# Half chunk loads, recurrent pieces put singly among weight products, chunk sums on two banks, 128-column sample reads and a later second group in a hybrid decoder step

## The chip, the cores and the metric

The kernel runs on one core of a Trainium2 chip. The metric is the device time of one execution in microseconds (us); less is better. TensorE is called PE in the rows, VectorE DVE, ScalarE ACT, GpSimd POOL and SyncE (which issues most transfers) SP. A group of instructions is named by its line, as L1695.

## What is computed

One inference step of a two-layer decoder trunk of width 1024 on 256 prompt tokens and 8 sample tokens (264 columns in all). Layer 0 is a gated linear recurrence (HGRN2) with 8 heads and a dense feed-forward block; layer 1 is a short convolution and a feed-forward block with 8 experts of which each token uses 2. The recurrence, which the change is about, is in the reference:

```python
def step(S, xs):                       # one chunk of 32 prompt tokens
    qc, kc, vc, Gc = xs
    g_last = Gc[:, -1]
    q_in = qc * jnp.exp(Gc)
    k_in = kc * jnp.exp(-Gc)
    A = jnp.where(mask, jnp.einsum('bthk,bshk->bhts', q_in, k_in), 0.0)
    o = jnp.einsum('bhts,bshv->bthv', A, vc) + jnp.einsum('bthk,bhkv->bthv', q_in, S)
    k_dec = kc * jnp.exp(g_last[:, None] - Gc)
    S = jnp.exp(g_last)[..., None] * S + jnp.einsum('bshk,bshv->bhkv', k_dec, vc)
    return S, o
...
S = jnp.exp(lft)[..., None] * S + kt[..., None] * vt[..., None, :]   # one sample token
o = jnp.einsum('bhk,bhkv->bhv', qt, S)
```

Its inputs come from a projection `xn @ w_in` (1024 to 4096), and its output, normalised per head and gated, goes through `w_out`.

## The kernel before

**Weights.** Every weight is float32 and is read once, in chunks of 2 MB. SP loads a chunk into one of three slots (`raw`). ScalarE copies each half of it (a "piece", 128 x 2048) to a rounded high part `whi` (L540 in the first layers, L736 and L800 in loops), VectorE subtracts to get the low part `wlo` (L933, L937, counted by `lo_done`), and TensorE makes three products per tile: L1608 to L1610 (L1994 to L1996 and L2040 in the experts). Three piece buffers exist before the experts, six there. A chunk is loaded when both pieces that were in its slot have a low part. SP takes its transfers strictly in the order in which they are written, and so do all engines take their instructions: the order of work is written out by hand for each engine, with semaphores between them.

**The recurrent layer.** Chunks 0 to 7 are the projection; 8 and 9 are `w_out`; chunk 10 is the first of the dense block. Each projected chunk is evacuated and scaled by VectorE (`scale_in`, L1016), which frees its four PSUM banks. There are two sets of four banks; chunks 5, 6 and 7 all use the second set, and each waits until the one before is evacuated. Heads go in two groups of four. For a group, VectorE makes the forget gate (`forget`, L1027 and after), a product scan (`products`, L1042), two reciprocals (`inverses`, L1048) and the scaled keys and queries (`keys_queries`, L1055 to L1060). TensorE turns keys and values (`turn_kv`, L1680), makes the scores (L1654), the sum of each 32-token chunk (`keys_values`, L1695), and turns padded rows of the samples (`turn_pads`, L1664). VectorE chains the chunk sums to states U (`states`, L1105), masks the scores (`mask_scores`, L1071) and takes low parts of the padded rows (`pad_low`, L1090). Then TensorE reads out within chunks (L1705) and across (L1714).

**Samples.** For each head the old states of the 8 samples are loaded into one of four slots, in the order of SP's list (`in_state`, `out_state`: a slot is loaded again after the state in it was read and stored). `outer` (L1729) makes the products of keys and values of four samples in bank 2; VectorE adds them to four states (L1126); the next `outer` waits for this (`state_b`), as it uses the same bank; `read_state` (L1738) reads the eight new states with matmuls of 32 columns of which one counts. `head_sums` (L1746) and `spread` (L1755) make the per-head norm, `normal_gate` and `low_out` (L1143 to L1153) the gated output, whose low part xl `out_half` waits for.

## Time and profile before

| | |
|---|---|
| median of 3 runs | 1640.7 us (1638.61 to 1641.03) |
| the profiled execution | 1638.8 us, span 1637.0 us |
| busy TensorE, VectorE, ScalarE | 1545.8, 1242.4, 930.5 us |
| moved by DMA | 484.47 MB, mean 296 GB/s |
| granted TensorE clock, mean of the span | 0.967 |

The profile is one execution. Clock 1.00 is 2.4 GHz, and it is granted at that or at 1.2 GHz, so a mean between says how the two are mixed. The projection starts at 21 us; the recurrence fills the time to 234 us; the second output product, the dense block, the convolution and the experts (660 to 1606 us) follow. In a timeline row, a bracket shows the idle time before the instruction and what ended it. A float32 matmul counts as two.

### The profile page before, as it was taken

Reading aid. Unit: us, or ns where it says so; the run is one execution under the profiler, and the core shown is the slowest. Engines: PE = TensorE matmul, PEld = TensorE weight load, DVE = VectorE, ACT = ScalarE, POOL = GpSimd, SP = SyncE. Lnnn points to the kernel's source line nnn. Section 1 sums busy time; section 2 is a strip of 40 time slices with the busy share of each in tenths; the row PEclk is TensorE's granted clock in tenths of the full one; section 3 lists DMA queues with packets and bytes.
Section 4 is the critical chain, followed back from the end, with each engine's and each line's share of the span. In section 5 each row is a group of like instructions: output and inputs, shape, how many; then the busy total and the mean of one; then the engine's idle time right before and its main releaser. Section 6 shows DMA issues by size and latency. Waiting matters only on the chain.

```text
span 1637.0 us, 22605 instructions
## 1 busy us (share of the span) xinstructions
PE 1545.8 (94%) x8766; PEld 1351.2 (83%) x8767; DVE 1242.4 (76%) x928; ACT 930.5 (57%) x653; POOL 42.1 (3%) x55
## 2 busy tenths in 40 slices
PE   6999978999998997999999999999999999999992
PEld 6999878999998996878878878888888888878882
DVE  5884647556657747888888888888988888878983
ACT  4432215343333335767677767767767777667671
POOL 1001100000000002000000000000000000000001
PEclk9998779999998998999999999999999999999996
DMA  7454146788854445999999999999999999999972
GB/s 251 160 173 145 49 159 253 261 318 300 306 189 148 175 156 226 380 370 357 382 362 382 372 360 367 373 371 364 397 381 357 379 385 367 363 370 377 384 279 93
DMA packets 208601, 484.47 MB, mean 296 GB/s; under 512 B 5498, under 2 KB 23002, under 8 KB 205484
## 3 DMA queue, kind: packets, MB, share of 16 engines
q1 hardware_dynamic: 204744, 473.66, 79.0%
q10 hardware_dynamic: 2532, 5.84, 0.9%
q0 software_dynamic: 1280, 4.33, 0.7%
q8 instruction: 33, 0.54, 0.1%
q14 instruction: 12, 0.10, 0.0%
HBM read 446.45 MB, written 37.40 MB: 296 GB/s over the span
## 4 chain that ended last, share of the span: by engine, by line
PE 63%; DMA 15%; DVE 12%; issue 5%; ACT 4%; DVEq 0%; ACTq 0%; POOL 0%; SPq 0%; POOLq 0%
DMA raw<-in_moe_w 14%; PE Q L2040 11%; PE Q L1608 8%; PE Q L1609 8%; PE Q L1610 8%; PE Q L1996 7%; PE Q L1994 7%; PE Q L1995 7%; DVE wlo L937 3%; ACT whi L800 3%; DVE wlo L933 2%; PE Q L1714 1%; PE Q L1738 1%; PE Q L2025 1%; DVE sr L971 1%
## 5 line engine op out<-in xcount | busy, mean ns | idle before, releaser
L937 DVE TENSOR_TENSOR wlo<-raw,whi 128x2048 fp32r<-128x2048 f32 x372 | 845.1, 2288 | 200.3 <-ACT whi L800 135.3
L800 ACT ACTIVATE whi<-raw 128x2048 fp32r<-128x2048 f32 x336 | 634.9, 1916 | 266.4 <-DMA raw<-in_moe_w 232.8
L1994 PE MATMUL Q<-whi,xgh 128*128 128x512 f32 x896 | 357.3, 399 | 3.0 <-issue 2.4
L1996 PE MATMUL Q<-whi,xgl 128*128 128x512 f32 x896 | 353.7, 395 | 0.0
L1995 PE MATMUL Q<-wlo,xgh 128*128 128x512 f32 x896 | 352.7, 394 | 0.0
L1608 PE MATMUL Q<-xh,whi 128*128 128x264 f32 x1024 | 299.9, 293 | 24.6 <-DVE xl L1153 7.5
L1609 PE MATMUL Q<-xl,whi 128*128 128x264 f32 x1024 | 297.1, 290 | 0.0
L1610 PE MATMUL Q<-xh,wlo 128*128 128x264 f32 x1024 | 295.5, 289 | 0.0
L1608 PEld LDWEIGHTS Q<-xh,whi 128*128 128x128 f32 x1024 | 199.2, 195 | 27.7 <-issue 23.4
L1994 PEld LDWEIGHTS Q<-whi,xgh 128*128 128x128 f32 x896 | 169.0, 189 | 41.0 <-issue 5.2
L1996 PEld LDWEIGHTS Q<-whi,xgl 128*128 128x128 f32 x896 | 168.9, 188 | 37.6
L1609 PEld LDWEIGHTS Q<-xl,whi 128*128 128x128 f32 x1024 | 199.2, 195 | 0.5
L1995 PEld LDWEIGHTS Q<-wlo,xgh 128*128 128x128 f32 x896 | 169.2, 189 | 36.6
L1610 PEld LDWEIGHTS Q<-xh,wlo 128*128 128x128 f32 x1024 | 198.6, 194 | 0.0
L2040 PE MATMUL Q<-whi,hth 128*128 128x512 f32 x448 | 177.3, 396 | 5.7 <-DVE htl L1526 5.7
L2040 PE MATMUL Q<-whi,htl 128*128 128x512 f32 x448 | 176.6, 394 | 0.0
L2040 PE MATMUL Q<-wlo,hth 128*128 128x512 f32 x448 | 176.0, 393 | 0.0
L540 ACT ACTIVATE whi<-raw 128x2048 fp32r<-128x2048 f32 x42 | 79.7, 1908 | 81.0 <-PE Q L1610 78.8
L736 ACT ACTIVATE whi<-raw 128x2048 fp32r<-128x2048 f32 x36 | 68.8, 1911 | 90.2 <-PE Q L1610 90.2
L933 DVE TENSOR_TENSOR wlo<-raw,whi 128x2048 fp32r<-128x2048 f32 x42 | 95.8, 2291 | 20.9 <-ACT whi L540 19.2
L2040 PEld LDWEIGHTS Q<-whi,hth 128*128 128x128 f32 x448 | 84.3, 188 | 28.6 <-DVE wlo L937 6.7
L2040 PEld LDWEIGHTS Q<-whi,htl 128*128 128x128 f32 x448 | 84.2, 188 | 18.6
(234 smaller groups left out, 1235.5 us busy)
## 6 DMA issues: line engine op xcount, KB each, us to landing
raw<-in_moe_w SPq DMA_DIRECT2D x168, 2048.0 KB, 9.9
raw<-in_ffn_w SPq DMA_DIRECT2D x21, 2048.0 KB, 8.9
raw<-in_hgrn_w_in SPq DMA_DIRECT2D x8, 2048.0 KB, 8.4
xg_rows<-zeros SPq DMA_DIRECT2D x6, 2048.0 KB, 13.2
y_rows<-zeros SPq DMA_DIRECT2D x6, 2048.0 KB, 13.4
raw<-in_conv_w_in SPq DMA_DIRECT2D x6, 2048.0 KB, 8.6
st<-in_state_hgrn SPq DMA_DIRECT2D x8, 512.0 KB, 4.1
raw<-in_hgrn_w_out SPq DMA_DIRECT2D x2, 2048.0 KB, 7.8
```

What stands on the lines that cost most here:

```text
L540: a.activation(rows_of(whi[:, buf, :], 4), raw_piece(p, slot, half), ACT.Copy).then_inc(hi_done, 1)
L736: a.activation(whi[:, base % SPLIT, :], raw[:, n % RAW, PW * (base % 2):PW * (base % 2 + 1)], ACT.Copy).then_inc(hi_done, 1)
L800: a.activation(bufs(q)[0], raw[:, n % RAW, PW * (q % 2):PW * (q % 2 + 1)], ACT.Copy).then_inc(hi_done, 1)
L933: v.tensor_tensor(rows_of(low, 4), raw_piece(p, slot, half), rows_of(high, 4).bitcast(F32), ALU.subtract).then_inc(lo_done, 1)
L937: v.tensor_tensor(low, raw[:, slot, PW * half:PW * (half + 1)], high.bitcast(F32), ALU.subtract).then_inc(lo_done, 1)
L1608: t_.matmul(out, w[wslice], xhi, start=start, stop=False, **kw)
L1609: t_.matmul(out, w[wslice], xlo, start=False, stop=False, **kw)
L1610: return t_.matmul(out, lo[wslice], xhi, start=False, stop=stop, **kw)
L1994: t_.matmul(out, xgh[:, kt, :], high[:, w], start=(kt == 0), stop=False)
L1995: t_.matmul(out, xgh[:, kt, :], low[:, w], start=False, stop=False)
L1996: mm = t_.matmul(out, xgl[:, kt, :], high[:, w], start=False, stop=(kt == DT - 1))
L2040: mm = t_.matmul(out, lhs[:, f, :], rhs[:, w], start=(begin and f == 0 and lhs is hth and rhs is high), stop=(last and f == 3 and lhs is h ...
```

## The change

Five things. A chunk is loaded by two transfers of 1 MB, one for each piece, each with its own semaphore and each waiting only for its own piece of the slot. The first group's pieces of TensorE, which stood in blocks after products, are put one by one between quarters of weight halves (chunks 4 to 7), and some of the second group's likewise (chunk 7 and `w_out`). Chunk sums use two banks in turn and not four; the scores and pads use the other two of the same set, so that the second group no longer has a set of its own for these (`at1`). `read_state` writes 128 columns for 32. VectorE makes the second group's gates after the first group's states, and each head's new states in two halves with other work between.

```diff
-    RD = 32
+    RD = 128
...
-        uses += ["rec0@0", "in5@1", "in6@1", "in7@1", "rec1@0", "spread0@1", "at1@1", "out00@1", "out01@1",
+        uses += ["rec0@0", "in5@1", "in6@1", "in7@1", "rec1@0", "spread0@1", "out00@1", "out01@1",
...
-                if not isinstance(n, int) or n >= RAW:
-                    sp.wait_ge(lo_done, n * 2 - (2 * RAW - 2))
                 k, w = src.shape[1], src.shape[2]
                 dst = raw[:, slot, :].rearrange("p (k w) -> p k w", k=k)
-                sp.dma_start(dst, src).then_inc(raw_loaded[slot], 16)
+                for half in range(2):
+                    if not isinstance(n, int) or n >= RAW:
+                        sp.wait_ge(lo_done, n * 2 - (2 * RAW - 1 - half))
+                    ks = slice(k // 2 * half, k // 2 * (half + 1))
+                    sp.dma_start(dst[:, ks, :], src[:, ks, :]).then_inc(raw_loaded[slot][half], 16)
...
-            in_state(4)
...
             in_state(3)
+            in_state(4)
             out_state(sp, 2)
             in_state(6)
             out_state(sp, 3)
+            in_state(7)
             in_state(5)
-            in_state(7)
             for h in range(4, DT):
...
             split_to(11)
+            keys_values_rows(0)
+            split_to(12)
+            first_state(0)
+            split_to(13)
+            gate_fn(4)
+            split_to(14)
+            pad_high(0)
+            split_to(15)
+            last_state(0)
             decays(1)
-            split_to(12)
-            gate_fn(4)
-            pad_high(0)
-            split_to(14)
-            keys_values_rows(0)
-            first_state(0)
             split_to(17)
+            heads_out(0)
             gate_fn(6)
-            last_state(0)
-            split_to(18)
-            heads_out(0)
             samples_out(0)
             squares_o(0)
+            split_to(18)
             root_o(0)
-            split_to(19)
             keys_values_rows(1)
             first_state(1)
...
+            def sample_half(u):
+
+                h, j = u // 2, u % 2
+                if j == 0:
+                    dve.wait_ge(sem(f"state_in{SLOT_OF[h]}"), 16 * NTH_IN[h])
+                dve.wait_ge(sem("outer_mm"), u + 1)
...
             keys_queries(0)
             scale_in(3)
-            split_to(10)
-            forget(1)
             split_to(11)
-            products(1)
+            scale_in(4)
+            states(0, 1, 2)
+            mask_scores(0)
             split_to(12)
-            scale_in(4)
-            mask_scores(0)
+            states(0, 2, 4)
+            split_to(13)
+            states(0, 4, 5)
             pad_low(0)
-            inverses(1, 0)
-            split_to(13)
-            inverses(1, 1)
+            states(0, 5, 7)
             split_to(14)
             scale_in(5)
-            states(0, 1, 4)
+            states(0, 7, 8)
+            forget(1)
             split_to(15)
-            states(0, 4, 6)
+            sample_half(0)
+            sample_half(1)
+            products(1)
+            sample_half(2)
+            inverses(1, 0)
+            sample_half(3)
+            split_to(16)
+            sample_half(4)
+            inverses(1, 1)
+            sample_half(5)
+            sample_half(6)
             keys_queries(1)
-            states(0, 6, 8)
             scale_in(6)
-            split_to(16)
+            sample_half(7)
+            split_to(17)
             pads(1)
-            for h in range(4):
-                sample_state(h)
-                if h < 2:
-                    split_to(17 + h)
+            split_to(18)
             inverse_o(0)
             scale_in(7)
             split_to(19)
+            mask_scores(1)
+            states(1, 1, 2)
             normal_gate(0)
-            states(1, 1, 4)
-            mask_scores(1)
             pad_low(1)
+            states(1, 2, 4)
             low_out(0)
             states(1, 4, 8)
-            sample_state(4)
-            sample_state(5)
+            for u in range(8, 13):
+                sample_half(u)
...
 
                 pe.wait_ge(sem("padded"), 2 * g + 2)
+                pe.wait_ge(sem("amask_ready"), g + 1)
...
-                    if c >= 4:
-                        pe.wait_ge(sem("u_ready"), 4 * (g * NC + c - 3))
+                    if c >= 2:
+                        pe.wait_ge(sem("u_ready"), 4 * (g * NC + c - 1))
                     for h in range(4):
-                        mm = t_.matmul(rec(g)[:, c % 4, P * h:P * (h + 1)], ktok[s, b, h, :], vtok[s, b, h, :],
+                        mm = t_.matmul(rec(g)[:, c % 2, P * h:P * (h + 1)], ktok[s, b, h, :], vtok[s, b, h, :],
...
-                if u % 8 == 0:
-                    pe.wait_ge(sem("u_ready"), 4 * (g + 1) * NC)
-                else:
+                if u % 8:
                     pe.wait_ge(sem("state_b"), 4 * u)
...
-            for c in range(5):
+            for c in range(4):
                 project(C_IN + c, f"in{c}", *(("xl_mix0", "mix0") if c == 0 else (None,)))
             pe.wait_ge(sem("ones_made"), 5)
-            before_quad(pe, "rec0")
+            in_half(4, 0)
+            turn_kv(0)
+            in_half(4, 1, lambda i: keys_values(0, 0, 1) if i == 2 else None)
             scores(0)
+            keys_values(0, 1, 2)
+            in_half(5, 0, lambda i: keys_values(0, 2 + i, 3 + i))
             turn_pads(0)
-            in_half(5, 0)
-            turn_kv(0)
-            in_half(5, 1)
-            keys_values(0, 0, 4)
-            in_half(6, 0, lambda i: keys_values(0, 3 + i, 4 + i) if i else None)
-            in_half(6, 1, lambda i: keys_values(0, 6 + i, 7 + i) if i < 2 else None)
-            in_half(7, 0, lambda i: outer(i))
+            in_half(5, 1, lambda i: keys_values(0, 5 + i, 6 + i))
+
+            def g0_first(i):
+                if i == 2:
+                    read_state(0)
+                outer(i)
+
+            def g0_second(i):
+                if i == 0:
+                    readout_across(0, 2)
+                    read_state(1)
+                    outer(4)
+                elif i == 1:
+                    readout_across(0, 3)
+                    outer(5)
+                    readout_across(0, 4)
+                else:
+                    read_state(2)
+                    outer(6)
+                    readout_across(0, 5)
+
+            in_half(6, 0, g0_first)
             readout_within(0)
-            read_state(0)
             readout_across(0, 1)
             outer(3)
-            readout_across(0, 2)
-            readout_across(0, 3)
-            read_state(1)
-            outer(4)
-            readout_across(0, 4)
-            readout_across(0, 5)
-            outer(5)
+            in_half(6, 1, g0_second)
             readout_across(0, 6)
+            outer(7)
             readout_across(0, 7)
-            outer(6)
-
-            def rest_of_samples(i):
+            in_half(7, 0, lambda i: read_state(3) if i == 0 else None)
+            head_sums(0)
+
+            def g1_second(i):
                 if i == 0:
-                    read_state(2)
-                    outer(7)
+                    turn_kv(1)
                 elif i == 2:
-                    read_state(3)
-
-            in_half(7, 1, rest_of_samples)
-            head_sums(0)
-            turn_kv(1)
+                    scores(1)
+
+            in_half(7, 1, g1_second)
+            keys_values(1, 0, 2)
+            turn_pads(1)
             spread(0)
-            keys_values(1, 0, 4)
-            before_quad(pe, "at1")
-            scores(1)
-            turn_pads(1)
-            keys_values(1, 4, 8)
-            out_half(0, 0)
+            keys_values(1, 2, 4)
+            out_half(0, 0, lambda i: keys_values(1, 4 + i, 5 + i))
+            keys_values(1, 7, 8)
+            outer(8)
             readout_within(1)
-            outer(8)
+            outer(9)
             readout_across(1, 1)
+            read_state(4)
+            outer(10)
             readout_across(1, 2)
-            outer(9)
             readout_across(1, 3)
+            outer(11)
             readout_across(1, 4)
-            outer(10)
-            read_state(4)
+            read_state(5)
+            outer(12)
             readout_across(1, 5)
-            outer(11)
-            readout_across(1, 6)
-            readout_across(1, 7)
-            outer(12)
-            read_state(5)
 
             def last_samples(i):
-                outer(13 + i)
-                if i == 1:
+                if i == 0:
+                    outer(13)
+                    readout_across(1, 6)
+                elif i == 1:
                     read_state(6)
+                    outer(14)
+                else:
+                    readout_across(1, 7)
+                    outer(15)
 
             out_half(0, 1, last_samples)
             read_state(7)
```

`split_to(p)` makes the high (ScalarE) or low part (VectorE) of all pieces below p. The helper names `rows_of`, `raw_piece` and `lo_out` go, since the halves of all chunks now lie apart.

On VectorE, at the end of the first group's chunk states: U is the chain of chunk states, st a slot of sample states, z a projected chunk, pa the scan. Before:

```order
L1105 SCALAR_TENSOR_TENSOR U<-U,plast,Q 128x128 x8
L1112 TENSOR_SCALAR U<-U,plast 128x128 x4
L1016 TENSOR_TENSOR z<-Q,rstd 128x1056
L933 TENSOR_TENSOR wlo<-raw,whi 128x2048
L1081 COPY kpad_94<-kk 128x12x8
L1081 COPY vpad_95<-z 128x12x8
L1126 SCALAR_TENSOR_TENSOR st_85<-st_85,z,Q 128x128 x8
L933 TENSOR_TENSOR wlo<-raw,whi 128x2048
L1126 SCALAR_TENSOR_TENSOR st_86<-st_86,z,Q 128x128 x8
L933 TENSOR_TENSOR wlo<-raw,whi 128x2048
L1126 SCALAR_TENSOR_TENSOR st_85<-st_85,z,Q 128x128 x8
```

And now:

```order
L930 TENSOR_TENSOR wlo<-raw,whi 128x2048
L1009 TENSOR_TENSOR z<-Q,rstd 128x1056
L1095 SCALAR_TENSOR_TENSOR U<-U,plast,Q 128x128 x4
L1102 TENSOR_SCALAR U<-U,plast 128x128 x4
L1020 TENSOR_SCALAR z<-z,lbs 128x264 x4
L1023 TENSOR_SCALAR kk<-z 128x1056
L1026 COPY pb<-z 128x4x9
L930 TENSOR_TENSOR wlo<-raw,whi 128x2048
L1116 SCALAR_TENSOR_TENSOR st_85<-st_85,z,Q 128x128 x8
L1033 MEMSET pa 128x4x9
L1035 SCALAR_TENSOR_TENSOR pa<-pa,pb 128x1056
L1037 COPY plast<-pa 128x32
```

The forget gate of the second group (z, kk, pb) and a low part now stand between the last U and the first sample states, and the scan behind them.

On TensorE, between the last product of chunk 7 (ahead of these rows now; before, ahead of the head sums) and the first output product. Before:

```order
L1746 MATMUL Q<-z,blk 128x264 x4
L1680 MATMUL Q<-ident,z 128x128 x8
L1680 MATMUL Q<-ident,pb 128x128 x8
L1755 MATMUL Q<-rs,row_84 128x264 x4
L1695 MATMUL Q<-vtok,ktok 128x128 x16
L1654 MATMUL Q<-z,pb 128x128 x8
L1664 MATMUL Q<-ident,kpad_94 96x128 x4
L1664 MATMUL Q<-ident,vpad_95 96x128 x4
L1695 MATMUL Q<-vtok,ktok 128x128 x16
L1608 MATMUL Q<-xh,whi 128x264
```

And now:

```order
L1692 MATMUL Q<-vtok,ktok 128x128 x8
L1665 MATMUL Q<-ident,kpad_94 96x128 x4
L1665 MATMUL Q<-ident,vpad_95 96x128 x4
L1750 MATMUL Q<-rs,row_84 128x264 x4
L1692 MATMUL Q<-vtok,ktok 128x128 x8
L1607 MATMUL Q<-xh,whi 128x264
L1608 MATMUL Q<-xl,whi 128x264
```

Head sums, turning and scores have moved up among products of chunk 7; half of the chunk sums has moved down among the output's products.

On VectorE at the same place, from the reciprocal of the head norm to xl; amask are the masked scores. Before:

```order
L1137 RECIPROCAL rs<-rs 128x264
L1016 TENSOR_TENSOR z<-Q,rstd 128x1056
L933 TENSOR_TENSOR wlo<-raw,whi 128x2048
L1143 TENSOR_TENSOR xn<-xn,Q 128x1056
L1147 SCALAR_TENSOR_TENSOR z<-xn,vecs,z 128x264 x4
L1105 SCALAR_TENSOR_TENSOR U<-U,plast,Q 128x128 x12
L1071 TENSOR_TENSOR amask<-Q,causal 128x1024
L1090 TENSOR_TENSOR ks_96<-Q,ks_96 32x512
L1090 TENSOR_TENSOR vs_97<-Q,vs_97 32x512
L1153 TENSOR_TENSOR xl<-z,xh 128x1056
```

And now:

```order
L1128 RECIPROCAL rs<-rs 128x264
L1009 TENSOR_TENSOR z<-Q,rstd 128x1056
L930 TENSOR_TENSOR wlo<-raw,whi 128x2048
L1064 TENSOR_TENSOR amask<-Q,causal 128x1024
L1095 SCALAR_TENSOR_TENSOR U<-U,plast,Q 128x128 x4
L1134 TENSOR_TENSOR xn<-xn,Q 128x1056
L1138 SCALAR_TENSOR_TENSOR z<-xn,vecs,z 128x264 x4
L1083 TENSOR_TENSOR ks_96<-Q,ks_96 32x512
L1083 TENSOR_TENSOR vs_97<-Q,vs_97 32x512
L1095 SCALAR_TENSOR_TENSOR U<-U,plast,Q 128x128 x8
L1144 TENSOR_TENSOR xl<-z,xh 128x1056
```

The mask has moved ahead of the gated output (xn, z), and the low parts of the pads (ks, vs) with eight U ahead of xl.

## Rows read from the trace of the kernel before

**Rows 1.** Busy time in stretches: span; PE, PEld, DVE, ACT, POOL; clock; DMA share; GB/s.

```profile
104.00:162.00 58.00, 55.27 (x401) 53.05 (x401) 33.61 (x75) 11.32 (x10) 7.91 (x6) 0.88 0.42 138
182.00:234.00 52.00, 41.99 (x256) 39.70 (x256) 25.28 (x63) 8.48 (x9) 7.33 (x7) 0.73 0.27 86
234.08:248.10 14.02, 14.02 (x96) 14.00 (x96) 5.38 (x7) 3.23 (x4) 1.78 (x1) 0.82 0.77 276
260.00:489.00 229.00, 228.88 (x1870) 228.67 (x1868) 137.72 (x79) 89.03 (x56) 0.00 (x0) 0.99 0.77 279
660.00:1606.00 946.00, 939.76 (x4204) 764.42 (x4203) 803.49 (x443) 671.81 (x447) 0.00 (x0) 1.00 0.98 365
```

**Rows 2.** Timeline of PE: start, us, line, operation; a chunk sum between weight products.

```profile
109.78 0.28 PE L1610 MATMUL Q<-xh,wlo 128*128 128x264 f32 x1
109.99 1.15 PE L1695 MATMUL Q<-vtok,ktok 32*128 32x128 f32 x8
111.07 0.39 PE L1608 MATMUL Q<-xh,whi 128*128 128x264 f32 x1
```

**Rows 3.** Timeline of PE: scores, turned rows, readouts, state read, outer product.

```profile
84.11 1.95 PE L1654 MATMUL Q<-z,pb 128*128 128x128 f32 x16
...
97.32 1.04 PE L1680 MATMUL Q<-ident,pb 128*128 128x128 f32 x8
...
133.56 1.95 PE L1705 MATMUL Q<-amask,vtok 128*128 128x128 f32 x16
135.34 1.87 PE L1738 MATMUL Q<-z,st 128*128 128x32 f32 x16
137.05 1.06 PE L1714 MATMUL Q<-z,U 128*128 128x32 f32 x8
137.94 0.51 PE L1729 MATMUL Q<-vbd,ks 96*128 96x512 f32 x1
138.28 0.98 PE L1714 MATMUL Q<-z,U 128*128 128x32 f32 x8
```

**Rows 4.** Timeline of DVE: the operations that the change moves.

```profile
57.26 3.45 DVE L1048 RECIPROCAL pb<-pa 128x528 f32<-128x528 f32 x1
...
70.38 1.25 DVE L1055 TENSOR_TENSOR pb<-kk,pb 128x1056 f32<-128x1056 f32 x1
...
74.29 1.26 DVE L1016 TENSOR_TENSOR z<-Q,rstd 128x1056 f32<-128x1056 f32 x1 [0.15 <-DVE z L1060]
...
78.00 1.40 DVE L1027 TENSOR_SCALAR z<-z,lbs 128x264 f32<-128x264 f32 x4
...
82.68 2.36 DVE L1042 TENSOR_TENSOR_SCAN pa<-pa,pb 128x1056 f32<-128x1056 f32 x1
...
131.80 2.29 DVE L933 TENSOR_TENSOR wlo<-raw,whi 128x2048 fp32r<-128x2048 f32 x1
...
144.44 1.12 DVE L1126 SCALAR_TENSOR_TENSOR st<-st,z,Q 128x128 f32<-128x128 f32 x4 [2.39 <-DMA st<-in_state_hgrn]
```

**Rows 5.** Timeline of SP: the store of the first sample state.

```profile
137.29 0.39 SPq L281 DMA_DIRECT2D out<-st  x1
```

**Rows 6.** DMA issues of the page: count, size, median us from issue to landing.

```profile
raw<-in_moe_w SPq DMA_DIRECT2D x168, 2048.0 KB, 9.9
...
st<-in_state_hgrn SPq DMA_DIRECT2D x8, 512.0 KB, 4.1
...
raw<-in_hgrn_w_out SPq DMA_DIRECT2D x2, 2048.0 KB, 7.8
```

**Rows 7.** Costliest groups of the page: the high part of a weight piece.

```profile
L540 ACT ACTIVATE whi<-raw 128x2048 fp32r<-128x2048 f32 x42 | 79.7, 1908 | 81.0 <-PE Q L1610 78.8
```

**Rows 8.** Waits in the expert stage: total us, times, longest.

```profile
ACT whi L800 <- DMA raw<-in_moe_w: 226.9, 139, 5.0
```

**Rows 9.** Waits of PE in the recurrent stage.

```profile
PE Q L1608 <- DVE xl L1153: 7.5, 2, 5.8
...
PE Q L1608 <- DVE wlo L933: 2.1, 2, 1.5
```

More of the change, by code:

```diff
@@ L271, in let_go @@
             return quad_free(name)
-        raw_loaded = [sem(f"raw_loaded{i}") for i in range(RAW)]
+        raw_loaded = [[sem(f"raw_loaded{i}_{half}") for half in range(2)] for i in range(RAW)]
         hi_done, lo_done, used = sem("hi_done"), sem("lo_done"), sem("pieces_used")
@@ L617, in pad_high @@
                 act.wait_ge(sem("ts_turned"), g + 1)
-                q = quad("at1" if g else "rec0")
+                q = quad(f"rec{g}")
                 for tile, bank in ((ks[g], 2), (vs[g], 3)):
@@ L797, in hi_m @@
                         loads, free = loads + reg, free + reg * 6
-                    act.wait_ge(raw_loaded[n % RAW], loads * 16)
+                    act.wait_ge(raw_loaded[n % RAW][q % 2], loads * 16)
                     act.wait_ge(used, free)
@@ L930, in then @@
                 dve.wait_ge(sem("dve_chain"), chained[0])
-            def lo_out(p, slot, half, high, low):
-                v.tensor_tensor(rows_of(low, 4), raw_piece(p, slot, half),
-                                rows_of(high, 4).bitcast(F32), ALU.subtract).then_inc(lo_done, 1)
             def lo_ins(slot, half, high, low):
@@ L1227, in _ @@
             add_out(0, 0)
-            sample_state(6)
             split_to(20)
-            sample_state(7)
+            for u in range(13, 16):
+                sample_half(u)
             add_out(0, 1)
```

77 lines of the change are left out of this document (32 added, 45 removed).

## Prediction

> **What bounds the kernel now.** I read the busy time by stretch first. From 260 us on TensorE hardly stops: 228.9 of 229 us in the dense layer, 939.8 of 946 us in the expert stage [rows 1]. Only about 6 us of the expert stage are waits, although ScalarE waits there 227 us for weights [rows 8]; the pieces are split far enough ahead. The stretch that has room is the recurrent layer from 104 to 234 us. There TensorE is idle 10 of the 52 us after 182, and the granted clock is 0.88 in one stretch and 0.73 in the other, so it stands for a part of them at 1.2 GHz instead of 2.4 [rows 1]. The share lost is 58 x 0.12 = 7 us and 52 x 0.27 = 14 us, part of it inside waits. The longest waits of weight products there end with xl (VectorE's low part of the gated output) [rows 9].
>
> **Prices.** At full clock the dense layer does 1870 products in 228.9 us, 0.122 us each [rows 1]: 1.46 us for a quarter of a weight half (12), 5.85 us for a half (48). A chunk sum put singly between products takes 1.08 us to the next product, which itself comes late by 0.1: 1.2 us [rows 2]. Scores, like the readout within, 1.8 us (133.56 to 135.34); turned keys and values 1.7 (twice the row of 8), turned pads 0.95 (I take half of the scores' price, 8 against 16); a state read 1.7, one chunk's readout across 0.9, an outer product 0.3 [rows 3]. VectorE: a reciprocal 3.45, keys and queries with their waits 3.9 (70.38 to 74.29), evacuation of a projection 1.26 and 0.25 until its banks are free, forget gate 2.3 (78.00 to 80.28), scan and its neighbours 2.7, a low part 2.29, four states 1.12 [rows 4]. A high part on ScalarE takes 1.9 [rows 7].
>
> **Wide state reads.** 128 columns for 32 in 64 matmuls. Eight matmuls with 32 columns take 1.71 us and eight with 128 (scores) 1.8 [rows 3]: some 0.1 per read, 0.7 in all, hidden or not. The trace does not show what the wider reads do to the clock; I come to that below.
>
> **Up to the end of chunk 5.** Turning keys and values after the first half of chunk 4 fills the wait of 1.5 us for a low part [rows 9]: the scores, behind chunk 4, start at 84.1 now [rows 3], so its second half at 78.2 and that wait at 76.7. I turn from 76.6 to 78.3. Then half of chunk 4 with one sum to 85.3; scores and a sum 87.9; half of chunk 5 with three sums 97.4; pads 98.3; the other half with three sums 107.8. U, mask and low parts are on time in this walk, since VectorE no longer has the second group's gates here. The two banks make a sum wait for U two chunks back; with four products of 1.46 us between sums that U (1.15) is done. Before, chunk 5 ended where the stretch from 104 begins [rows 1], with 7.5 us of sums still to come, so some 4 us are gained.
>
> **Stall A.** Chunk 6 starts when chunk 5 is evacuated, 109.4. The first outer product goes in after a quarter, and the second, two quarters in, at 112.6, waits for the first four new states, since both use bank 2. VectorE has in front of these: evacuation 1.5, the last U 1.15, four scalings 0.9, the second group's forget gate 2.3, a low part 2.3, then the states 1.15. They end at 117.2. TensorE loses 4.6 us; chunk 6's first half ends at 122.5 (with the first state read), the readout within and the third outer product at 125.5.
>
> **Stall B.** On VectorE follow the scan 2.7, four states, one reciprocal 3.45, four states and only then the low part 15, done at 129.5. SP's queue holds the second half of the first dense chunk, which waits for just that piece, ahead of the store of state 0; the load of state 2 waits for that store. Store and load took from 137.29 to 144.44 before [rows 4, 5], 7.15 us; so state 2 is there at 137, or at 139.6 if the half chunk ahead of it in the queue takes its 2.5 us. I take 138.5. TensorE stands from 132.3 until 139.7: 7.4 us. The fifth half of states is ahead of everything else of VectorE, so the second reciprocal, keys and queries come after it too: a wait of 2.0 before the third state read and of 1.9 before chunk 7, whose banks chunk 6 still holds. Chunk 7 with head sums, turning and scores inside ends at 171.9. Before it ended at 162, where that stretch ends, without these 5.6 us: 4 us lost by here.
>
> **Stalls C and D.** Scores of group 1 are masked after piece 18's low part. Its high part waits for chunk 7's end and stands behind the copy of the first chunk sum: 0.6 + 1.9 + 2.3 + 1.4 from the first sum at 172.7 give 178.9; TensorE has 1.4 us of sums: it waits 5.6. Then the pads and the spread 1.7 (180.6) and two sums to 182.0. Chunk out needs xl, and on VectorE come gate product 1.5, gates 1.7, pads' low parts 1.45, eight U 2.3, xl 1.25: 188.8. TensorE waits 6.8. Before, the output product started at 182, where the next stretch begins [rows 1].
>
> The reordered state loads of group 1 are issued by 180 and needed after 200: nothing.
>
> **From there to the second output product.** 5.85 x 2 for products, 4.4 sums, 1.8 within, 2.4 outer, 6.3 across, 7 reads, 2.8 head sums and spread make 36.4 us of work; the waits are the last U 1.0, states 2, the banks 1.9 and the norm's tail, some 10 us, which is left as it is. That is 51 us, to 240 us. Before it was 52 (182 to 234, with the low clock). So at full clock throughout: **+6 us**.
>
> **The clock.** After the wait of 5.8 us ahead of 234.08 the next 14.0 us of products had a clock of 0.82 [rows 1, 9]: 2.5 us lost. The after kernel has four stalls of 4.6 to 7.4 us. Bounds: nothing lost (below nothing is excluded, as the walk is already at full clock), or as much as before in these stretches, 7 + 14 = 21 us. By the nearest row, four times 2.3: **+9**. The wide reads and the interleaving work against it, the stalls for it.
>
> **Half loads.** Two issues per chunk instead of one, and the first half waits for one low part less. A lone load of 0.5 MB lands after 4.1 us and one of 2 MB after 7.8 [rows 6]: 3.7 us for 1.57 MB, 425 GB/s, behind 2.9 us that do not shrink. ScalarE so gets each first half some 2.5 us sooner. In the dense layer TensorE has no wait to give back. In the experts it has 6.2 [rows 1], plus about 2 at their start: bounds 0 and -8, I take **-4**. The loss side: a chunk is consumed each 946/168 = 5.63 us and lands 9.9 after its issue [rows 1, 6], so the next one is always under way and the 2.9 us are covered; at 425 GB/s 2 MB take 4.9, so splitting costs nothing until it adds 0.7 us of transfer per chunk, and 17 us for each 0.1 beyond.
>
> The Trainium skill ("DMA: Bandwidth & Descriptors", section "Anatomy of one DMA — SWDGE (gpsimd) path") speaks against halving: it states a fixed cost of about 2.0 us per DMA plus bytes at 436 GB/s, with half of the efficiency lost at about 860 KB. If nothing overlapped, two halves would by it take 8.8 us a chunk, an estimate, and the expert stage some 530 us longer. The rows on size agree in form (2.9 us and 425 GB/s), and those on landing (9.9 us against 5.63 a chunk) show that in this kernel transfers do overlap.
>
> **Sum.** The profiled execution took 1638.8 us (span 1637.0), 2 below the median of the runs, 1640.7. 1638.8 + 6 + 9 - 4 = **1650**.
>
> **Rivals.** (1) *The clock stays up* (not slower): wide reads and products around every piece keep it at its upper level in all of the stage. Then +6 at full clock, -2.5 for the products behind 234, -4: 1638. For it: the sums put singly at 107 to 120 lie in the stretch with 0.88, the blocks without products in that with 0.73. Against: the stalls. It decides if the clock from chunk 7 to the second output product is over 0.95; with all 8 us of the experts' waits back it is 1634, faster. (2) *Half transfers run slower* in the experts, where the queue is near full: at 0.1 us a chunk beyond the 0.7, 1650 + 4 + 17 = 1671. Against: four fifths of the queue's rate suffice. (3) *State 2 is not late*, or other waits that I add one after the other overlap: without stall B and its two followers (11 us) it is 1639, no change. (4) *Half loads do nothing* because all is hidden: 1654, within the main case.
>
> **Chances.** Main case 1643 to 1661: 0.60. Rival 1: 0.17, half of it faster. Rival 3, or stalls shorter still: 0.17, some two thirds faster. Rival 2: 0.06. About 0.2%, 3.3 us, is what this measurement can tell from no change. Faster: 0.08 + 0.11 = 0.20; same 0.14; slower 0.66. Range 1633 to 1661.
>
> **What would show it.** In the trace of the changed kernel: an outer product waiting 4 to 5 us for states in chunk 6; one waiting 6 to 9 us, with VectorE waiting for the load of a state; 5 to 6 us before the turned pads of group 1 (mask) and 6 to 8 before the first output product (xl); the second output product at 245 to 253 instead of 234; the clock there under 0.9; expert stage 2 to 6 us shorter. I am wrong if the stalls are not there, or if the expert stage changes by more than 10 us.

## The result: slower by 1.2%, by two terms of the wrong size

The changed kernel takes 1661.05 us (median of 4 runs, 1657.29 to 1661.14) where the kernel before took 1640.77 (4 runs); the ratio is 1.0119, with a 95% interval of 1.0103 to 1.0136. The forecast was 1650 with a range of 1633 to 1661, so the sign was right and the time lies at the upper end, a little outside. The profiled execution of the changed kernel took 1661.1 us (span 1659.3).

First the stretch that ends with the second output product. Each row gives the stretch and its length, TensorE's busy time with the number of instructions, the granted clock, the DMA share and GB/s. Both kernels do the same work from 70 us to that product. Kernel before:

```profile
core 0: us, PE busy (x), PEclk, DMA share, GB/s
70.00:234.05 164.05, 143.61 (x1009) 0.84 0.37 119
680.00:1600.00 920.00, 915.17 (x4094) 1.00 0.99 367
```

And the changed one, with some stretches inside:

```profile
109.00:162.00 53.00, 33.57 (x225) 0.77 0.36 105
...
202.00:208.00 6.00, 5.75 (x24) 0.50 0.00 0
208.00:214.00 6.00, 6.00 (x26) 0.50 0.00 0
214.00:220.00 6.00, 6.00 (x27) 0.51 0.00 0
...
70.00:266.85 196.85, 152.22 (x1013) 0.80 0.33 99
...
680.00:1600.00 920.00, 919.86 (x4131) 1.00 1.02 377
```

The second output product starts 32.8 us later, at 266.89 instead of 234.08. TensorE's idle time in the stretch grew from 164.05 - 143.61 = 20.4 to 44.6 us, by 24.2; its busy time grew by 8.6. Part of the busy time is the low clock: adding up, for each microsecond, TensorE's busy time times what the granted clock lacks to 1.00 gives 23.0 us lost before and 26.7 after. So the lower clock makes 3.7 of the 8.6; the other 4.9 are there at full clock too and fit the chunk sums put singly (1.2 us each, where a block of four takes 2.8) and the wider reads. From 202 to 220, in the output product with single chunk sums, TensorE stands at 1.2 GHz and is idle only for the first quarter of a microsecond; a sum there takes 2.07 us instead of the 1.15 of [rows 2].

The waits of the recurrent stage (engine and line, what was waited for, us in total, times, longest; DVEq is a signal in VectorE's queue), and the places of the four long ones on TensorE:

```profile
PE Q L1724 <- DVE st L1116: 15.8, 2, 10.7
...
DVE st L1116 <- DMA st<-in_state_hgrn: 12.2, 1, 12.2
PE Q L1607 <- DVE xl L1144: 11.4, 2, 5.8
PE Q L1665 <- DVEq L1068: 5.6, 1, 5.6
PE Q L1607 <- DVEq L1011: 3.9, 2, 2.3
```

```profile
119.20 0.77 PE L1724 MATMUL Q<-vbd,ks 96*128 96x512 f32 x1 [5.16 <-DVE st L1116]
...
147.17 0.77 PE L1724 MATMUL Q<-vbd,ks 96*128 96x512 f32 x1 [10.65 <-DVE st L1116]
...
190.83 1.06 PE L1665 MATMUL Q<-ident,kpad 128*96 128x128 f32 x4 [5.60 <-DVEq L1068]
...
202.25 0.56 PE L1607 MATMUL Q<-xh,whi 128*128 128x264 f32 x1 [5.59 <-DVE xl L1144]
...
266.89 0.56 PE L1607 MATMUL Q<-xh,whi 128*128 128x264 f32 x1 [5.76 <-DVE xl L1144]
```

These are stalls A to D of the forecast, at their places; [rows 9] had only the wait for xl of 5.8 us, the last of these rows, among the long ones. Behind the second stands state 2. SyncE's queue shows why it is late: the second half of dense chunk 10 goes first, the store of state 0 behind it holds the queue until 141.38, and only then the load of state 2 is issued. On VectorE, low part 15, for which that half chunk waits, ends at 131.44 + 2.29 = 133.73, and the first use of state 2 follows at 145.90.

```profile
133.76 0.37 SPq L317 DMA_DIRECT2D raw<-in_ffn_w  x1
134.23 0.45 SPq L272 DMA_DIRECT2D out<-st  x1
141.38 0.37 SPq L353 DMA_DIRECT2D st<-in_state_hgrn  x1
```

```profile
131.44 2.29 DVE L930 TENSOR_TENSOR wlo<-raw,whi 128x2048 fp32r<-128x2048 f32 x1
145.90 1.12 DVE L1116 SCALAR_TENSOR_TENSOR st<-st,z,Q 128x128 f32<-128x128 f32 x4 [12.16 <-DMA st<-in_state_hgrn]
```

In the experts ScalarE hardly waits for weights any more (10.5 us instead of the 226.9 of [rows 8]), and 1 MB lands after 7.6 us where 2 MB took 9.9 [rows 6]. The wait, and the row of DMA issues:

```profile
ACT whi L797 <- DMA raw<-in_moe_w: 10.5, 13, 1.9
```

```profile
raw<-in_moe_w SPq DMA_DIRECT2D x323, 1024.0 KB, 7.6
```

From the experts' first product to the last it is 975.1 us before (634.05 to 1609.1) and 964.7 after (666.50 to 1631.2): 10.4 gained. So +32.8 and -10.4 make 22.4; the two profiled executions are 22.3 apart.

### The profile page after: what moved, and what is told of

It reads as the page before. It is cut to its first block, busy times and chain, and to the rows that moved or that the text cites. A ratio compares the mean times of both kernels' runs of the same rounds, so it can differ in the third digit from the quotient of the medians.

```text
span 1659.3 us, 23297 instructions
## 1 busy us (share of the span) xinstructions
PE 1549.9 (93%) x8766; PEld 1358.4 (82%) x8767; DVE 1245.0 (75%) x928; ACT 945.0 (57%) x653; POOL 39.0 (2%) x55
## 4 chain that ended last, share of the span: by engine, by line
PE 89%; DVE 7%; DMA 2%; issue 1%; ACT 1%; POOL 0%; DVEq 0%; POOLq 0%; ACTq 0%; SPq 0%
PE Q L2049 19%; PE Q L2005 12%; PE Q L2004 12%; PE Q L2003 12%; PE Q L1607 9%; PE Q L1608 9%; PE Q L1609 9%; DVE wlo L930 2%; PE Q L2034 1%; PE Q L1733 1%; PE Q L1692 1%; DVE sr L964 0%; DVE st L1116 0%; PE Q L1984 0%; PE Q L1711 0%
## 5 line engine op out<-in xcount | busy, mean ns | idle before, releaser
L797 ACT ACTIVATE whi<-raw 128x2048 fp32r<-128x2048 f32 x336 | 643.1, 1921 | 184.7 <-PE Q L2005 85.2
L535 ACT ACTIVATE whi<-raw 128x2048 fp32r<-128x2048 f32 x42 | 79.8, 1908 | 126.1 <-PE Q L1609 124.1
L733 ACT ACTIVATE whi<-raw 128x2048 fp32r<-128x2048 f32 x36 | 68.8, 1911 | 90.2 <-PE Q L1609 90.2
L2049 PEld LDWEIGHTS Q<-wlo,hth 128*128 128x128 f32 x448 | 84.1, 188 | 19.3
```

The costliest lines, as they stand in the source:

```text
L535: a.activation(whi[:, buf, :], raw[:, slot, PW * half:PW * (half + 1)], ACT.Copy).then_inc(hi_done, 1)
L733: a.activation(whi[:, base % SPLIT, :], raw[:, n % RAW, PW * (base % 2):PW * (base % 2 + 1)], ACT.Copy).then_inc(hi_done, 1)
L797: a.activation(bufs(q)[0], raw[:, n % RAW, PW * (q % 2):PW * (q % 2 + 1)], ACT.Copy).then_inc(hi_done, 1)
L2049: mm = t_.matmul(out, lhs[:, f, :], rhs[:, w], start=(begin and f == 0 and lhs is hth and rhs is high), stop=(last and f == 3 and lhs is h ...
```

## Experiments

Twelve kernels ran, five rounds each, beside the kernel before on the same chip. The ratio is to the kernel before, which had medians of 1639.1 to 1640.1 us in these comparisons. The last four columns are of the profiled execution: its time, the start of the second output product, and, from 70 us to that start, TensorE's idle time and what its busy time lost to the lower clock (added up as above).

| kernel | us | ratio, 95% interval | profiled | 2nd output | idle | clock |
|---|---|---|---|---|---|---|
| before | 1640.8 | 1 | 1638.8 | 234.1 | 20.4 | 23.0 |
| changed | 1661.1 | 1.0119 (1.0103 to 1.0136) | 1661.1 | 266.9 | 44.6 | 26.7 |
| before, half loads | 1630.0 | 0.9938 (0.992 to 0.9956) | 1634.2 | 240.3 | 22.4 | 26.3 |
| before, half loads, 128-column reads | 1619.1 | 0.9881 (0.9859 to 0.9903) | 1618.9 | 223.6 | 22.0 | 9.6 |
| the same, 256 columns | 1627.7 | 0.9934 (0.9915 to 0.9952) | 1628.9 | 236.3 | 22.3 | 8.4 |
| the 128-column one, sums on two banks | 1632.5 | 0.9959 (0.9944 to 0.9975) | 1633.7 | 238.8 | 25.7 | 18.2 |
| the 128-column one, single sums | 1626.5 | 0.9934 (0.9913 to 0.9954) | 1624.4 | 231.1 | 26.2 | 9.8 |
| changed, states first on the queue | 1648.7 | 1.0054 (1.0035 to 1.0073) | 1654.9 | 261.1 | 39.1 | 25.8 |
| changed, samples first | 1653.8 | 1.0091 (1.0068 to 1.0114) | 1652.5 | 258.6 | 44.6 | 17.4 |
| changed, mask first | 1650.8 | 1.0078 (1.0053 to 1.0103) | 1648.2 | 255.0 | 42.8 | 14.0 |
| changed, sums in a block | 1650.2 | 1.0057 (1.0039 to 1.0075) | 1650.8 | 257.6 | 41.9 | 21.5 |
| changed, these four | 1635.1 | 0.9973 (0.9958 to 0.9987) | 1635.0 | 242.5 | 32.1 | 14.8 |
| changed, these four and two more | 1633.9 | 0.9965 (0.9952 to 0.9978) | 1636.6 | 243.3 | 28.4 | 19.6 |
| changed, 32-column reads | 1667.3 | 1.0148 (1.0121 to 1.0176) | 1668.4 | 272.8 | 43.0 | 34.4 |

The differences below are between medians of different comparisons, on different chips, and are good to some 3 us: by the ratios, samples first is 4.6 us under the changed kernel and not 7.3, and all four together 24 and not 25.9.

**Half loads alone, in the old order.**

```diff
-                sp.dma_start(dst, src).then_inc(raw_loaded[slot], 16)
+                for half in range(2):
...
+                    sp.dma_start(dst[:, ks, :], src[:, ks, :]).then_inc(raw_loaded[slot][half], 16)
```

> The kernel before with one part of the change alone: every 2 MB chunk in two loads of 1 MB, each half with its own count. Theory (the expert stage gains what it gained in the changed kernel, 975.1 to 964.7 us from its first product to its last, and the recurrent stage's loss of 32.8 us comes from the new order there): 1630 us, the second output product still at about 234 us. Rival (the half loads themselves delay the recurrent stage's state loads and cost there): second output product several us after 234, and a time of 1635 to 1645. Forecast on record (experts gain 4): 1637.

Measured 1630.0, 10.1 us below the kernel before beside it: the theory's time. ScalarE's waits for weights in the experts are as good as gone:

```profile
ACT whi L795 <- DMA raw<-in_moe_w: 3.5, 5, 0.8
```

The second output product came at 240.3 in the profiled execution, which is what the rival wanted, but that execution was the slowest of the six (1634.2; the others 1628.9 to 1632.5), and its idle time there is within 2.0 us of that before. The clock makes 3.3 more. Whether the half loads move that stage in the other executions too, no trace shows.

**The store of state 0 and the load of state 2 first on SyncE's queue.**

```diff
-            chunk(C_FFN, kp(ffn_w1[0])[:, :, 0:FW])
             out_state(sp, 0)
             in_state(2)
+            chunk(C_FFN, kp(ffn_w1[0])[:, :, 0:FW])
```

> The changed kernel with one thing undone in the order of SyncE's queue: the store of state 0 and the load of state 2 stand ahead of the first dense chunk's two halves. Theory (the second stall, 10.7 us at 147.2, is the queue's: the store is held behind the half chunk that waits for low part 15 and then shares the way with its 1 MB): the load of state 2 lands by about 138 instead of 145.9, the outer product's wait falls to 3 to 5 us, 1649 to 1655. Rival (the store takes its 7 us whatever is ahead of it, or the wait only moves to the reciprocal behind it): 1658 to 1662, unchanged.

Measured 1648.7, 12.3 less than the changed kernel: the theory, a little past its lower end. The queue, and VectorE's first use of state 2, which now waits for TensorE only:

```profile
125.81 0.38 SPq L272 DMA_DIRECT2D out<-st  x1
129.02 0.37 SPq L353 DMA_DIRECT2D st<-in_state_hgrn  x1
```

```profile
134.81 1.12 DVE L1116 SCALAR_TENSOR_TENSOR st<-st,z,Q 128x128 f32<-128x128 f32 x4 [0.62 <-PE Q L1724]
```

From the store's issue to the issue of the load, which waits for it, are 129.02 - 125.81 = 3.2 us with no weight load on the way; next to the half chunk it was 141.38 - 134.23 = 7.15. The stall is down from 10.65 to 2.16 us. State 3, whose store and load still stand behind the chunk, is now the late one (VectorE waits 6.5 us for it at 146.9). The profiled execution is the slowest of the eight (1654.9): it shows 5.5 us less idle time and hardly a better clock, so about half of the 12.3 us is in no trace.

**Reads of 32 columns in the changed kernel.**

```diff
-    RD = 128
+    RD = 32
```

> The changed kernel with state reads of 32 columns again instead of 128. Theory (the low clock follows the stalls, the reads' width does nothing for it): the reads get some 1 to 2 us shorter (20.7 us for 128 of them after, 18.5 before), the granted clock in 200 to 255 us stays near 0.69, 1658 to 1661. Rival 1 (wide reads hold the clock up): it falls further, 1664 or more. Rival 2 (wide reads are themselves what the chip answers with the lower clock): clock over 0.8 in that stretch, 1650 or less.

Measured 1667.3, 6.2 more: my theory fell, rival 1 holds, though one of the six runs took 1655.2 and the intervals of the two ratios overlap. The trace is plain: 7.7 us more are lost to the clock, and the idle time is 1.6 less. The clock from 109 to 162 is 0.72 (0.77 in the changed kernel), and chunk 7 ends at 189.9 instead of 183.6 with the same stalls ahead of it:

```profile
109.00:162.00 53.00, 35.80 (x218) 0.72 0.36 105
```

**The last four sums in a block ahead of the output product.**

```diff
-            out_half(0, 0, lambda i: keys_values(1, 4 + i, 5 + i))
-            keys_values(1, 7, 8)
+            keys_values(1, 4, 8)
+            out_half(0, 0)
```

> The changed kernel with the second group's last four chunk sums in one block ahead of the first output product instead of singly among its quarters. In the changed kernel that product, with the sums in it, ran from 202 to 220 us at a clock of 0.50 with TensorE fully busy. Theory (the sums of 32 rows among the products keep the clock at its lower level once a stall has taken it there): 12 quarters without them, the clock back at its upper level within 220, 5 to 9 us gained, 1652 to 1656, although the xl that the product waits for comes no earlier. Rival (the stalls around it alone set the clock, however the sums are put): within 2 us of 1661. A third case (a block of sums that waits for U bank by bank adds a stall): 1662 or more.

Measured 1650.2, 10.9 less, more than the theory's 5 to 9, and its reason holds only half. The block takes the place of the wait for xl at 202 (5.59 us); of that, 3.1 us come back as a wait of the sums for U, and what is left of the waits for xl is the one before the second output product:

```profile
PE Q L1607 <- DVE xl L1144: 5.8, 1, 5.8
...
PE Q L1692 <- DVE U L1095: 3.1, 1, 3.1
```

The rest is the clock, 0.76 from 200 to 220 instead of 0.50. Whether that was the sums' doing, the run with single sums in the old order answers below.

**The mask first, on VectorE.**

```diff
             inverse_o(0)
+            mask_scores(1)
             scale_in(7)
             split_to(19)
-            mask_scores(1)
```

> The changed kernel with the second group's mask ahead of the evacuation of chunk 7 and of low part 19 on VectorE, and nothing else. Theory (the third stall, 5.6 us at 190.8, is the mask's place): turned pads start by 186 instead of 190.8, the output product starts 3 to 5 us sooner, 1655 to 1658. Rival (the wait for xl behind it grows by as much): 1660 to 1662.

Measured 1650.8, 10.2 less, more than the theory's 3 to 6 us. The turned pads start at 183.14 without a wait, the output product at 196.67 instead of 202.25; the wait for xl is still 6.0, and sums wait 2.8 us for U. So the stall left its place, but of its 5.6 us only 1.8 are gone from the idle time; 12.7 of what the profiled execution gained are the clock. In the output product it is up again:

```profile
200.00:220.00 20.00, 18.29 (x125) 0.89 0.07 20
```

**The first two sample updates first, on VectorE.**

```diff
+            sample_half(0)
+            sample_half(1)
             forget(1)
+            sample_half(2)
             split_to(15)
-            sample_half(0)
-            sample_half(1)
             products(1)
-            sample_half(2)
-            inverses(1, 0)
             sample_half(3)
+            inverses(1, 0)
```

> The changed kernel with the first two sample updates ahead of the second group's forget gate and of low part 15 on VectorE. Theory (the first stall, 5.16 us at 119.2, is that place): the second outer product goes in by 115, and the clock stays at its upper level until the second stall; but low part 15 comes later and with it the half chunk, the store and the load of state 2 behind it, so that the second stall grows by about what the first gives back: 1657 to 1663. Rival (each stall costs by itself): 1651 to 1655.

Measured 1653.8: the rival. The first stall is down to 0.2 us, and the second grew, as the theory said, but by 2.2 us only:

```profile
PE Q L1724 <- DVE st L1116: 13.4, 3, 12.8
```

The first stall gave 5 us and the second took 2.2 back, so the theory's mechanism is there at less than half its size. Other waits took back the rest: the idle time to the second output product is 44.6 us, as in the changed kernel. That product starts 8.3 us sooner by the clock alone, which is 0.78 instead of 0.50 from 200 to 220.

**All four edits of order.** The four diffs above together.

> The changed kernel with four edits of order: the store of state 0 and the load of state 2 ahead of the first dense chunk, the first group's first two sample updates ahead of the second group's forget gate on VectorE, the second group's mask ahead of the evacuation of chunk 7, and its last four sums in a block ahead of the output product. Theory (the recurrent stage's loss of 32.8 us is the stalls, with the low clock that each leaves behind, so it goes with them): the waits of 5.2, 10.7, 5.6 and 5.6 us fall to under 2 each, and 1661 less 12.3 and 10.9 (the two edits measured) and some 6 to 10 for each of the other two gives 1618 to 1634. Rival (VectorE has that much work and is late somewhere else): 1636 to 1645.

Measured 1635.1, just past the theory's end and short of the rival's: 25.9 us come back, where the four alone gave 12.3 + 10.9 + 10.2 + 7.3 = 40.7. They share what they repair: 12.5 us of idle time and 11.9 of low clock went. The waits that are left:

```profile
PE Q L1692 <- DVE U L1095: 6.3, 2, 3.5
PE Q L1607 <- DVEq L1011: 5.9, 2, 4.3
PE Q L1607 <- DVE xl L1144: 5.8, 1, 5.8
PE Q L1733 <- DVEq L1123: 4.0, 4, 1.7
```

**Half loads and 128-column reads in the old order.**

```diff
-    RD = 32
+    RD = 128
...
-                    n = (RD + B) * (h % 4) + RD + b
+                    n = 512 - B * (h % 4 + 1) + b
```

> The kernel before with half chunk loads and state reads of 128 columns, in the old order. Theory (from the run with narrow reads, 6.2 us slower than the changed kernel: 128 columns bring the clock back sooner): 1622 to 1627, with a granted clock over that of the same kernel with 32 columns (0.79 in 109 to 162 us, 0.57 in 200 to 220). Rival (in the old order the reads stand in blocks and their width changes nothing, or costs its own 1 to 2 us): 1629 to 1632.

Measured 1619.1, the fastest kernel of the study, and better than the theory: 10.9 us under the same kernel with 32 columns. The profiled executions have the same idle time (22.4 and 22.0 us); what went is the loss to the clock, 9.6 us for 26.3. The two rows of each are the stretch with the first group's reads and readouts, and 4 us inside it. With 32 columns:

```profile
109.00:162.00 53.00, 50.27 (x317) 0.79 0.32 101
...
154.00:158.00 4.00, 4.00 (x21) 0.50 0.00 0
```

And with 128:

```profile
109.00:162.00 53.00, 47.88 (x361) 0.97 0.41 125
...
154.00:158.00 4.00, 4.00 (x37) 1.00 0.52 145
```

TensorE is fully busy in both rows of 4 us; with 32 columns it runs at 1.2 GHz there. The 128 matmuls of the reads take 21.1 us with 32 columns and 15.7 with 128, four times the columns in less time.

**256 columns.** Against the run before:

```diff
-    RD = 128
+    RD = 256
```

> The old order with half chunk loads and state reads of 256 columns instead of 128 (the run with 128 gave 1619.1 us, that with 32 gave 1630.0). Theory (what the wide reads give is the clock, and with 128 columns it already stays up through both blocks of reads; more columns only cost time): 64 reads longer by some 0.1 us each, 1622 to 1628. Rival (the clock lost in 162 to 255 us, 0.76 to 0.82 there, comes back with wider reads still): 1612 to 1618.

Measured 1627.7: the theory's time, not its price. The clock to the second output product is higher still (0.94 over its stretch, 0.92 with 128), but the reads take twice as long, 15.6 us more and not the 6 that the theory took:

```profile
L1729 PE MATMUL Q<-z,st 128*128 128x256 f32 x128 | 31.3, 400 | 0.0
```

**Chunk sums on two banks, in the old order.**

```diff
-                    if c >= 4:
-                        pe.wait_ge(sem("u_ready"), 4 * (g * NC + c - 3))
+                    if c >= 2:
+                        pe.wait_ge(sem("u_ready"), 4 * (g * NC + c - 1))
...
-                        mm = t_.matmul(rec(g)[:, c % 4, P * h:P * (h + 1)], ktok[s, b, h, :], vtok[s, b, h, :],
+                        mm = t_.matmul(rec(g)[:, c % 2, P * h:P * (h + 1)], ktok[s, b, h, :], vtok[s, b, h, :],
```

VectorE reads the same two banks, and the readout within waits for the last U of its group, as in the changed kernel.

> The old order with half chunk loads, 128-column reads and the chunk sums on two banks instead of four, so that a sum waits for the state update of two chunks back. Theory (in blocks of four sums the two banks make TensorE wait for VectorE, twice per group): 4 to 10 us slower than 1619.1, with waits of the sums for U of 1 to 4 us each in the trace. Rival (the updates keep up and the banks cost nothing): 1618 to 1621.

Measured 1632.5, 13.3 more, past the theory's upper end. The sums wait for U, only in the second group for long:

```profile
PE Q L1686 <- DVE U L1096: 6.4, 2, 3.8
```

In part these waits replace the one for xl, so the idle time grows by 3.7 us only; the loss to the clock grows by 8.6. Of that, 3.4 us are lost in the first group, where TensorE stands at 1.2 GHz from 108 to 114 with 0.2 us of waits before it. The kernel with half loads and four banks has a shorter such fall at the same place (0.50 from 108 to 110), so it isn't shown that the two banks make this one.

**Two more edits of order on the four.**

```diff
-            chunk(C_FFN, kp(ffn_w1[0])[:, :, 0:FW])
             out_state(sp, 1)
             in_state(3)
+            chunk(C_FFN, kp(ffn_w1[0])[:, :, 0:FW])
...
             states(1, 1, 2)
-            normal_gate(0)
             pad_low(1)
             states(1, 2, 4)
+            normal_gate(0)
             low_out(0)
```

> The run with four edits of order (1635.1 us) with two more: the store of state 1 and the load of state 3 also ahead of the first dense chunk on SyncE's queue, and the second group's first state updates ahead of its gate product on VectorE. Theory (what is left of the new order's price is still late data: VectorE waits 6.4 us for state 3 at 143.7, which holds keys, queries and the evacuation that chunk 7 waits 4.3 us for; and sums wait 6.3 us for updates): 1624 to 1629. Rival (the rest lies in the order of TensorE's own pieces, the low clock in 162 to 200 us above all): 1632 to 1636.

Measured 1633.9, which is what the rival said: state 3 is on time (VectorE no longer waits for it, the wait for chunk 6's banks falls from 4.3 to 2.7 us), and hardly anything comes of it: the idle time falls by 3.7 us, the loss to the clock grows by 4.8. The sums' waits for U went up:

```profile
PE Q L1692 <- DVE U L1095: 7.9, 3, 4.4
```

**Single sums among the output product, in the old order.** The diff of the sums in a block, the other way round, in the old order (there the block stands behind the turned pads), on the kernel with half loads and 128 columns.

> The old order with half chunk loads and 128-column reads, and the second group's last four sums put singly among the quarters of the first output product, as the changed kernel has them. Theory (they stop filling the wait for xl, 1.7 us with the block, and hold the clock at its lower level through that product, as at 202 to 220 us in the changed kernel): 1624 to 1630. Rival (single sums among products are as good as a block, and only the stall ahead of them hurt in the changed kernel): 1617 to 1622.

Measured 1626.5, 7.4 more: the theory's time, and half of its reason. The wait for xl grows from 1.7 to 5.7 us, since the sums no longer fill it; idle time to the second output product grows by 4.2 us, and single sums take 3.1 more at full clock. But the loss to the clock is the same (9.8 us for 9.6): it comes back, with the single sums among the quarters:

```profile
182.73 0.56 PE L1599 MATMUL Q<-xh,whi 128*128 128x264 f32 x1 [5.73 <-DVE xl L1144]
```

```profile
182.00:186.00 4.00, 3.27 (x13) 0.50 0.00 0
186.00:190.00 4.00, 4.00 (x30) 0.96 0.00 0
190.00:195.00 5.00, 5.00 (x39) 1.00 0.01 3
```

So single sums do not by themselves hold the clock down; behind the same wait the changed kernel stood at 0.50 for 18 us, this one for some 4. What made the difference is open.

## Why the forecast was right in sign and short in size

**Up to chunk 5: near.** It ended at 109.1 for a forecast of 107.8.

**Stalls A to D: there, and mostly of their size.** 5.16 for 4.6, 10.65 for 7.4, 5.60 for 5.6, 5.59 for 6.8. The runs that undo the place of A, B and C make each stall small, so the causes that the forecast named are shown; of D the block of sums shows that it can be filled. What such a run gains is another matter: with A or C gone most of the idle time came back elsewhere, and the gain is the clock's. In B the state came at 145.9 instead of 138.5. Of these 7.4 us, 4.2 are low part 15, done at 133.7 and not at 129.5, as VectorE ended the first new states 1.9 later and then waited twice for outer products (1.0 and 1.6 us). TensorE came as much later itself; the stall is longer by the other 3.2. The step that failed in it is that store and load take 7.15 us together, with 2.5 for the half chunk at most ahead of them: the store alone took that long next to the 1 MB, and 3.2 us without it.

**The clock: the step that failed, 9 us taken and 26.7 measured.** The forecast put the second output product at 240 with the clock always up; it came at 266.9. The low clock makes the difference: TensorE lost 26.7 us to it, in seven stretches (119 to 125, 147 to 155, 162 to 166, 190 to 197, 202 to 220, 223 to 230 and 240 to 248) and not in four of 2.3 each. Without them it would be at 240.2, so the walk holds. So do its waits as a sum, 44.6 us for the 44.8 of the forecast, partly by luck: B was 3.2 longer, its followers, D and the waits of the last part as much shorter. I had two bounds, 0 and the 21 us of the kernel before, and chose by the one row of products behind a wait [rows 1]; the 26.7 lie beyond both. The choice left out two things. One is arithmetic: the +6 set a walk at full clock against a stage of before that contains its own loss, 23.0 us from 70 to 234, so a changed stage that loses as much has those 23 to add again. Seen so, the changed kernel loses only 3.7 us more to the clock than the kernel before; what it costs is idle time, 24.2 us, and work at full clock, 4.9. The other is what lowers the clock. I tied it to stalls alone, but the old order also loses it where no wait is, in blocks of pieces that are mostly 32 columns wide: in the kernel before TensorE is busy for all of this row's 10 us, at half the clock.

```profile
140.00:150.00 10.00, 10.00 (x48) 0.51 0.49 146
```

The Trainium skill ("TensorE: Matmul & The Clock Gate", section "HAM oscillation — how this bites in real kernels") ties the lower clock to waits between groups of matmuls; stall B and the half clock behind it agree with that (10.65 us of wait, 0.50 in 146 to 154), and the row above shows a low clock with no wait ahead.

**The wide reads: costed at nothing, worth 10.9 us** in the old order and 6.2 in the new one. Rival 1 held that they keep the clock up all the time; they raise it in both orders, but in the new one 26.7 us are lost to it all the same.

**Half loads: -10.4 for -4, past my own bound of 8.** The mechanism was right: ScalarE's waits for weights went, and alone they gave 10.1. The bound of 8 was TensorE's idle time. From the experts' first product to their last that falls from 8.1 to 1.6 us, so 6.5 came back; the other 3.9 are shorter busy time, which I have not traced to rows. A change of the expert stage by more than 10 us was one of the forecast's own signs of being wrong. Halving did not cost what the Trainium skill ("DMA: Bandwidth & Descriptors", section "Anatomy of one DMA — SWDGE (gpsimd) path") would give if nothing overlapped; its figures are for transfers that GpSimd issues, and these are SyncE's. Here 1 MB lands after 7.6 us where 2 MB took 9.9, and 377 GB/s moved instead of 367.

**The two banks: costed at nothing.** I took it that with products between the sums U is always in time. In the first group it is. In the second, where sums stand in pairs and blocks, they make 6.4 us of waits in the old order. With the lower clock of that run, not all of which is shown to be theirs, they cost 13.3.

**The sum of parts.** With the terms as measured, 1638.8 + 6 + 26.7 - 10.4 = 1661.1, the time of the profiled execution. From the other side: half loads -10.1, wide reads -10.9, two banks +13.3 and single sums +7.4, each added in the old order, make -0.3; so some 20 us are left for the walk itself, stalls A to C with it. Each of these is good to some 3 us only. The four edits took 25.9 off the changed kernel and leave 1635.1, near the 1632.5 of the old order with two banks, with nearly the same wait of sums for U (6.3 and 6.4). That the two banks are what is left of the new order's price is argued from that; the new order with four banks wasn't tried.

## What to carry to other kernels

When a step is moved, its whole cost is what waits behind it on each in-order queue: here a half load that waits for a late low part held a store, the store held a load, and the load held VectorE and TensorE. Compare a walk at full clock only with a walk at full clock, or price the low clock in both. Split what a run gains into idle time and clock before naming its cause: taking a stall away often moved the wait and changed the clock. And run the parts of a bundled change singly: two of the parts here (half loads and wide reads) were worth 21 us, and the rest took 41.

## What the runs showed of the hardware

TensorE stood at 1.2 GHz while it was busy all the time (0.51 over 10.00 busy us), in blocks of matmuls with mostly 32 columns. With reads of 128 columns the clock of the same blocks was 0.97 over 53 us (0.79 with 32), in one kernel; two others with such reads had 0.90 and 0.85 there. The padded reads were faster than the narrow ones, 15.7 us for 21.1, and 256 columns took it too far, 31.3. Behind waits of 5.6 and 5.7 us the clock stayed at 1.2 GHz for 18 us in one kernel and for some 4 in another, and no run shows why. The runs of one kernel spread by 1.6 to 13.3 us, also with wide reads (1.6, 5.1, 4.3 and 8.3 us in the old order); that the clock makes this spread is likely, but wasn't measured by itself. A store of 0.5 MB next to a load of 1 MB took 7.15 us from its issue to the issue that waited for it, alone 3.2.
